# Attention in a decoder trunk: the values of two units weighed in one visit, and the projection quarters between them placed anew

**Profile.** One profiled execution on the slowest core, in us unless ns is written; L12 is line 12 of the kernel. 1 busy time (PEld: TensorE's weight loads), 2 busy tenths in 40 slices (PEclk: granted clock), 3 DMA queues, 4 the chain that ended last, 5 costly groups with the idle time before them and its releaser, 6 DMA issues.

```text
span 1966.2 us, 26071 instructions
## 1 busy us (share of the span) xinstructions
PE 1936.8 (99%) x10793; PEld 1635.7 (83%) x10793; DVE 1112.3 (57%) x1552; ACT 631.6 (32%) x789; POOL 910.8 (46%) x600
## 2 busy tenths in 40 slices
PE   8999999999999999999999999999999999999997
PEld 8888888978788888888988888898988888888886
DVE  2756472575573665654476656265544775556555
ACT  4333242264423233322233332232232123323321
POOL 4454454543324455545445536453443345355544
PEclk9999999999999999999999999999999999999999
DMA  7232323321104333132423232332222213333321
GB/s 241 96 103 77 129 86 105 94 69 66 61 22 150 115 100 108 65 107 86 150 86 108 75 118 91 102 108 65 87 65 65 65 54 119 107 114 101 100 72 43
DMA packets 135589, 185.51 MB, mean 94 GB/s; under 512 B 3232, under 2 KB 119088, under 8 KB 135472
## 3 DMA queue, kind: packets, MB, share of 16 engines
q1 hardware_dynamic: 135312, 183.59, 28.4%
q10 hardware_dynamic: 160, 0.26, 0.1%
HBM read 181.48 MB, written 2.10 MB: 93 GB/s over the span
## 4 chain that ended last, share of the span: by engine, by line
PE 94%; DVE 4%; ACT 1%; DMA 0%; issue 0%; SPq 0%; POOL 0%; DVEq 0%; ACTq 0%
PE psum L1513 30%; PE psum L1514 29%; PE psum L1515 29%; PE psum L1823 2%; PE psum L1764 1%; PE psum L1537 1%; PE psum L1777 1%; PE psum L1796 1%; DVE arena L1228 0%; DMA raw<-in_ffn_w 0%; DVE arena L1229 0%; PE psum L1851 0%; DVE x L1118 0%; PE psum L1854 0%; PE psum L1841 0%
## 5 line engine op out<-in xcount | busy, mean ns | idle before, releaser
L693 POOL TENSOR_TENSOR w_lo<-raw,w_hi 128x512 fp32r<-128x512 f32 x524 | 850.3, 1656 | 913.7 <-ACT w_hi L764 889.1
L1513 PE MATMUL psum<-xt_hi,w_hi 128*128 128x512 f32 (+1 forms) x1824 | 676.4, 371 | 2.2 <-DVE w_lo L1379 0.9
L1514 PE MATMUL psum<-xt_lo,w_hi 128*128 128x512 f32 (+1 forms) x1824 | 671.4, 368 | 0.0
L1515 PE MATMUL psum<-xt_hi,w_lo 128*128 128x512 f32 (+1 forms) x1824 | 671.2, 368 | 0.0
L1513 PEld LDWEIGHTS psum<-xt_hi,w_hi 128*128 128x128 f32 x1824 | 344.2, 189 | 66.3 <-issue 5.5
L1515 PEld LDWEIGHTS psum<-xt_hi,w_lo 128*128 128x128 f32 x1824 | 344.2, 189 | 57.4
L1514 PEld LDWEIGHTS psum<-xt_lo,w_hi 128*128 128x128 f32 x1824 | 344.4, 189 | 55.8
L764 ACT ACTIVATE w_hi<-raw 128x2048 fp32r<-128x2048 f32 x132 | 252.0, 1912 | 342.0 <-PE psum L1515 340.1
L1078 DVE SCALAR_TENSOR_TENSOR x<-psum,x 128x512 f32<-128x512 f32 x224 | 145.6, 685 | 131.5 <-PE psum L1515 128.3
L778 ACT ACTIVATE gate<-psum 128x512 f32<-128x512 f32 x88 | 52.6, 599 | 308.7 <-PE psum L1515 308.7
L1118 DVE SCALAR_TENSOR_TENSOR x<-psum,x 128x512 f32<-128x512 f32 x124 | 83.1, 688 | 106.0 <-PE psum L1515 105.8
(11 more groups left out here) (182 smaller groups left out, 2184.7 us busy)
## 6 DMA issues: line engine op xcount, KB each, us to landing
raw<-in_ffn_w SPq DMA_DIRECT2D x115, 1024.0 KB, 5.4
raw_odd<-in_ffn_w SPq DMA_DIRECT2D x16, 1024.0 KB, 5.1
raw<-in_hgrn_w_in SPq DMA_DIRECT2D x16, 1024.0 KB, 5.5
raw<-in_attn_w_in SPq DMA_DIRECT2D x9, 1024.0 KB, 5.3
raw<-in_attn_w_out SPq DMA_DIRECT2D x4, 1024.0 KB, 5.6
raw<-in_hgrn_w_out SPq DMA_DIRECT2D x4, 1024.0 KB, 4.9
lng<-in_ln_g SPq DMA_DIRECT2D x6, 512.0 KB, 4.3
lnb<-in_ln_b SPq DMA_DIRECT2D x6, 512.0 KB, 5.4
```

Source lines behind the costliest of these rows:

```text
L693: op = pool.tensor_tensor(w_lo[:, slot_of[s], cols], raw[:, slot_of[s], cols], w_hi[:, slot_of[s], cols].bitcast(F32), ALU.subtract)
L1513: pe.matmul(out_, w[0], xs[0], start=first, stop=False)
L1514: pe.matmul(out_, w[0], xs[1], start=False, stop=False)
L1515: return pe.matmul(out_, w[1], xs[0], start=False, stop=last)
```

**Timings so far.**

| | before |
|---|---|
| median of 3 runs | 1968.87 us (1967.56 to 1968.96) |
| the profiled execution | 1967.88 us, span 1966.2 us |
| PE (TensorE matmul) busy | 1936.8 us, 99% of the span |
| DVE (VectorE) busy | 1112.3 us, 57% |
| ACT (ScalarE) busy | 631.6 us, 32% |
| POOL (GpSimd) busy | 910.8 us, 46% |
| granted TensorE clock | 0.997 of full speed |

**Reference program.**

```python
def hybrid_attention(x, w_in, sinks, w_out):
    proj = x @ w_in
    qa, ka, va, qb, kb, vb = jnp.split(proj, EVEN_SPLITS, axis=-1)
    oa = swa_sink_attention(qa, ka, va, sinks, slopes[:8])   # softmax(q k^T - slope * distance) v
    ob = moba_attention(qb, kb, vb, slopes[8:])
    return jnp.concatenate([oa, ob], axis=-1) @ w_out
```

**Patch.** The values of unit u - 1 and of unit u are now weighed one behind the other, after the transposes of unit u (u odd). One quarter still follows each unit's transposes; the further ones stand behind each pair of units, in the numbers of the new `FILLS`. No operation of any engine is added or taken away.

```diff
-FILLS = {u: (1, (0, 1, 1, 1, 2, 1, 2, 1, 2, 1, 2)[u] if u < 11 else int(u == 12)) for u in range(UNITS[4])}
+FILLS = [1, 3, 2, 3, 5, 1, 0, 0, 0, 0]
...
         for u in range(UNITS[4]):
             steps.append(("turn_probs", u))
             if u + 3 < UNITS[4]:
                 steps.append(("scores", u + 3))
             if u + 2 < UNITS[4]:
                 steps.append(("norm_probs", u + 2))
-            steps += fill(FILLS[u][0])
-            steps += [("values", u)] + fill(FILLS[u][1])
+            steps += fill(1)
+            if u % 2:
+                steps += [("values", u - 1), ("values", u)] + fill(FILLS[u // 2])
         return steps + fill(2)
```

**Estimate beforehand.** The prediction took TensorE to bound the attention stage, at full clock: 5.0 us of new waits less 3.1 us saved by merged visits, 1.9 us slower, gives 1970.8 us, 8 times in 10 between 1967.3 and 1974.3 us.

**Effect.** The edit hardly moved the run time (+0.26%).

The changed kernel takes 1972.63 us (median of 8 runs, 1970.72 to 1974.53), the kernel before, run beside it, 1967.70 us (median of 8). The ratio is 1.0026, 95% interval 1.0017 to 1.0036: 4.9 us slower.

What follows compares the result with a forecast made beforehand.

Steps and rivals of the forecast that it cites:

- the stated range: Whole kernel: 1970.8 us predicted, 8 times in 10 between 1967.3 and 1974.3 us.
- What merging saves: Attention on TensorE: ten merged visits save about 0.35 us each, less some for transposes following values less often; 3.1 us taken.
- The waits for ScalarE: Attention, scores waiting for the query store: 0.9 us more at unit 4, 2.1 at unit 8, 1.2 at unit 14.
- the account used for unit 8: Unit 8's scores: store came 3.34 us after the last projection matmul began, about 1.2 us covered, so 2.1 us new.
- The waits for VectorE: Attention: the down quarter that waited 1.48 us for VectorE's addition loses 0.8 us of values ahead of it.
- The forecast's way to a faster kernel: Attention: VectorE's longer steps remove the 1.48 us wait, new waits under 2 us in all; about 1966.3 us.

**Why the prediction had the right sign and too small a size.**

The change puts the values of two attention units into one visit of TensorE and gives the quarters of the projections, which fill the time between units, new places. It made the kernel 4.9 us slower (1967.70 to 1972.63 us, ratio 1.0026, 1.0017 to 1.0036). 1.9 us slower was forecast, from 5.0 us of new waits less 3.1 us saved. The measured time lies inside the stated range, but 0.72 was put on "within 0.2%" and only 0.20 on slower than that, which is what came. In the profiled executions the attention grew by 4.1 us. The 2.2 us that the sum missed are 0.86 us of waits for VectorE and 1.6 us for TensorE's clock at half speed, which the sum did not have, less about 0.2 us saved beyond the forecast.

**The main cause** is that TensorE, the bounding engine, waits for ScalarE's store of the queries: the first scores of a group of units (units 4, 8 and 14) now come straight behind the quarter that yields the group's last queries, with only transposes between. These waits grew from 1.12 to 5.27 us. With that quarter put one unit earlier in each group, and the merged visits kept, they were gone, and the kernel took 1965.87 us: 6.8 us less than the changed kernel and 2.1 us less than the kernel before (ratio 0.9990, 0.9981 to 0.9999).

The attention, from the first scores to the first matmul behind the last values, can be added up for one profiled execution of each kernel. "Waits" are the idle times of TensorE in it that the timeline lays to ScalarE or VectorE; "half clock" is the time lost by matmuls of 512 columns 0.43 us apart instead of 0.23; the last column is the stage less both:

| kernel | stage, us | waits for ScalarE | waits for VectorE | half clock | rest |
|---|---|---|---|---|---|
| before | 396.92 to 564.56: 167.64 | 1.12 | 1.48 | 0 | 165.04 |
| changed | 396.27 to 568.00: 171.73 | 5.27 | 3.14 | 1.6 | 161.72 |
| merge alone | 397.09 to 565.79: 168.70 | 2.94 | 2.26 | 1.6 | 161.90 |
| new places alone | 397.31 to 567.15: 169.84 | 2.24 | 3.30 | 0 | 164.30 |
| changed, all last query quarters earlier | 397.60 to 563.68: 166.08 | 0 | 3.16 | 1.6 | 161.32 |
| changed, only the first of them earlier | 397.62 to 565.60: 167.98 | 3.22 | 3.16 | 0 | 161.60 |

Point by point:

- **What merging saves** was forecast at 3.1 us, from the edges of one visit in the trace (0.09 us into it, 0.17 us inside, 0.11 us out of it). That held: with the merge alone, every quarter where it was, the rest is 3.14 us shorter than before, and in all four kernels with merged visits 3.1 to 3.7 us. Not all of this is merging: with the new places alone, visits apart, the rest is 0.74 us shorter too. There transposes stand directly behind values in 13 places instead of 8, by the list of steps, so there are fewer edges; that this makes the 0.74 us is not shown. At the new places merging itself is worth 2.6 us (164.30 to 161.72). The merge alone took 1968.75 us, no different from before (ratio 1.0005, 0.9996 to 1.0014): in its profiled execution 2.6 us more of waits and 1.6 us at half clock stood against the saving. The Trainium skill, page "TensorEngine Tiling (Array Packing)", section "Key Properties", says that changing the tiling mode drains TensorE. The trace fits that: values matmuls, with weights 64 wide, between matmuls with weights 128 wide cost an edge of 0.09 us on one side and 0.11 us on the other; no run here separates a drain from another cost of the edge.
- **The waits for ScalarE** were forecast at 0.9, 2.1 and 1.2 us more (units 4, 8 and 14), 4.2 in all. They came out at 0.94, 2.06 and 1.15 us more (1.12 to 5.27, 4.15 in all). Merging alone makes 0.94 us of this (unit 4), the new places alone 1.12 us (unit 8); the other 2.1 us come only with both, because either one left some cover standing. The forecast took the gap between the last query matmul and unit 4's scores in the kernel before and subtracted what would still cover it; why the store comes when it does was no part of it. The trace of the changed kernel shows why: in ScalarE's order the store stands behind the exponentials of the unit before, which wait for VectorE's maximum. At units 4 and 8 four exponentials stand there and the store begins 2.2 us after its input is ready; at unit 14 only two, and it is 1.1 us. For unit 14 the forecast gave 1.2 us without working it out, and the account used for unit 8 would have given 2.1, so that this term came out is partly luck.
- **The waits for VectorE** were forecast to grow by 0.8 us and grew by 1.66 (1.48 to 3.14). The step that was wrong was to look at one down quarter only (a quarter of the output projection, whose results VectorE adds to x), the one that waited already: its wait grew by just 0.28 us (1.48 to 1.76); what made up the other half microsecond is not shown. Two others got waits of 0.90 and 0.48 us. The first comes from the new places: a down quarter now stands straight behind scores, and VectorE has that unit's logits and maximum and another unit's division to do before it adds the piece of x (L1119) for which the next one waits. Ahead of TensorE's wait that ended at 476.41 VectorE did, in the changed kernel:

```profile
472.24 1.22 DVE L1148 TENSOR_REDUCE neg_max<-arena 128x2 f32<-128x1024 f32 x1
473.57 2.19 DVE L1186 TENSOR_SCALAR arena<-arena,inv_sum 128x384 f32<-128x384 f32 x2
475.67 1.27 DVE L1119 SCALAR_TENSOR_TENSOR x<-psum,x 128x512 f32<-128x512 f32 x2
```

  With the new places alone and the visits apart this wait was 1.81 us. The second, 0.48 us, comes from merging: the quarters there are where they were, but the values that stood ahead of the transposes and the down quarter have moved away. In the kernel before:

```profile
549.99 1.09 PE L1796 MATMUL psum<-arena 128*64 128x128 f32 x16
551.01 0.87 PE L1777 MATMUL psum<-ident,hid 128*128 128x128 f32 x6
551.64 0.48 PE L1513 MATMUL psum<-w_hi,a_hi 128*128 128x512 f32 x1
```

  With the merge alone the wait was there (0.49 us), with the new places alone it was not. The forecast's way to a faster kernel, that VectorE's steps would remove the 1.48 us wait, did not come about in any of these kernels.
- **The clock** was missing from the sum. In the profiled execution it fell to half speed behind the first 2.06 us wait and cost 1.6 us. Where it falls is not fixed: behind another wait of 2.06 us in the same execution it held, and in the kernel with all last query quarters earlier it fell behind a wait of 1.77 us, where the same wait (1.76 us) had no such effect in the changed kernel. Over its runs the changed kernel takes 1970.72 us at a mean clock of 0.997 and 1974.53 us at 0.994, so time and clock scatter together. With only the first wait taken away the attention of the profiled execution got 3.75 us shorter, the wait and the half clock; the median of the runs came down by 1.8 us only, and their mean clock still went from 0.997 down to 0.994.

The sum for the profiled executions: waits 5.81 us more, 1.6 us of half clock, 3.3 us saved, 4.1 us longer in the attention. These two executions as a whole differ by 3.4 us (1967.88 to 1971.28), mostly because the changed one reached the attention 0.65 us earlier. The medians differ by 4.9 us. That the remaining 1.5 us are further falls of the clock is likely from the mean clocks of the runs (0.996 to 0.998 in 33 runs of the kernel before, 0.994 to 0.997 in the eight of the changed one), but not shown. How much of the clock's loss belongs to each wait stays open.

**What to carry to other kernels.**

When a list of steps is regrouped to save edges, go through every step on the bounding engine that takes another engine's result and ask what stood between the two before: the work that moved away was also the cover for a latency. Count the cover from when the other engine can begin in its own order, not from when its input is ready; here a store of 0.57 us came 2.2 us late because it stood behind exponentials. The regrouping and the places of the filling work are two changes, and each has to be measured by itself: the regrouping alone left the time as it was, the new places alone cost 2.9 us, and only with the query quarters earlier did the 3 us saved at the edges become a gain of 2.1 us.

**What the runs showed of the hardware.**

A pause of TensorE of about 2 us can be followed by some 3.7 us at 1.2 GHz, which cost 1.6 us each of the three times that it was seen in the attention (the changed kernel, the merge alone, and the one with all last query quarters earlier). Waits of the same length, 2.06 us ending at 452.76 in the changed kernel and 2.07 us ending at 450.39 in the one with only the first query quarter earlier, were followed by full speed. So a wait that is added to a bounding TensorE can cost nearly twice its length.

Such falls are not new with the change. In the kernel before the clock fell behind two waits outside the attention, to 0.57 in the stretch from 1358 to 1360 us and to 0.50 from 1480 to 1482 us:

```profile
1355.22 1.12 PE L1823 MATMUL psum<-arena 128*64 128x32 f32 x32 [2.62 <-DVE arena L1230]
1477.93 1.12 PE L1823 MATMUL psum<-arena 128*64 128x32 f32 x32 [1.92 <-DVE arena L1230]
```

The first of these falls is in all six profiled executions, the second in five of them. So the scatter of a kernel's runs need not come from its attention: the kernel before, whose clock held there in the profiled execution, scatters by 4 us as well (1965.66 to 1969.61 in 33 runs).
